# Merging the forward scan and the mixing stage of a hybrid backbone block into one loop over chunks

## The edit

The forward loop and the mixing stage become one loop. In turn cc the scan works on chunk cc, and the mixing steps work on chunks 2 to 5 behind it. TensorE issues the 16 output matmuls of a tile in four blocks of four, each set between two exponent groups; they gather in one PSUM bank (OB), and transposes and scores share another (TB), so the scores are copied to SBUF by ScalarE. Two norm steps move from ScalarE to GpSimd, and the modulation of h2 becomes VectorE work in place, bf16 to bf16. The last four turns of the loop run inside the first half of the FFN (`tail_at`), after its second, fourth, sixth and eighth pair of gate and up columns. The stage signals "scan" and "mix" are gone. To make room in SBUF, z, B and C are written to DRAM once during the backward states and read back by chunk, and the mixed x is written to DRAM and read again by tile for the last residual. h2 and the FFN's hidden values are put into buffers that the scan has freed.

```diff
+    z_d = nc.dram_tensor("z_spill", [128, 16 * 768], BF16, kind="Internal").ap()
+    bc_d = nc.dram_tensor("bc_spill", [128, 16 * 1024], BF16, kind="Internal").ap()
+    x1_d = nc.dram_tensor("x_mixed", [T, D], F32, kind="Internal").ap()
...
+            pool.wait_ge(*z_st.at())
+            pool.wait_ge(*bc_st.at())
+            pool.dma_start(out=wout, in_=wout_d.rearrange("(k p) n -> p k n", p=128)).then_inc(*wo_ld.landed())
+            pool.dma_start(out=woutr, in_=woutr_d.rearrange("(k p) n -> p k n", p=128)).then_inc(*wor_ld.landed())
+            for cc in range(2, LAST + 2):
+                if cc in (13, 16):
+                    pool.wait_ge(*omm.at(7 if cc == 13 else 12, 1))
+                    pool_gate_up(pool, 0 if cc == 13 else 1)
+                pool_step(pool, cc)
...
+        def sp_spill(sp):
+
+            sp.dma_start(out=z_d, in_=z_tok.rearrange("p a b -> p (a b)")).then_inc(*z_st.landed())
+            sp.dma_start(out=bc_d, in_=BC.rearrange("p a b c -> p (a b c)")).then_inc(*bc_st.landed())
+            sp.wait_ge(*bc_st.at())
+            sp.wait_ge(*z_st.at())
...
+        def sp_x_again(sp, c):
+            if c == 2:
+                sp.wait_ge(*btr.at(order_b[-1]))
+            if c >= 5:
+                sp.wait_ge(*x1_st[c % 3].at(c - 3))
+                sp.wait_ge(*ns.at(c - 3))
+            sp.dma_start(out=xr[c % 3], in_=x_d[(c - 2) * 128:(c - 1) * 128, :]).then_inc(*x_in[c % 3].landed(c))
+
+        def sp_x_mixed(sp, c):
+            sp.wait_ge(*res.at(c))
+            sp.dma_start(out=x1_d[(c - 2) * 128:(c - 1) * 128, :], in_=xr[c % 3]).then_inc(*x1_st[c % 3].landed(c))
+
...
         def pe_scores(pe, cc):
-            t0 = (cc - 2) * 128
-            if cc >= 4:
-                pe.wait_ge(*wmu.at(cc - 2, 3))
+
+            pe.wait_ge(*bc_ld[cc % 3].at(cc))
+            if cc >= 5:
+                pe.wait_ge(*ynT.at(cc - 3))
+            elif cc >= 3:
+                pe.wait_ge(*scp.at(cc - 1))
             for g in range(4):
-                ins = pe.matmul(PB(SC[cc % 2])[:, g * 128:(g + 1) * 128], lhsT=xbcBC[:, g, t0:t0 + 128], rhs=xbcBC[:, 4 + g, t0:t0 + 128],
+                ins = pe.matmul(PB(TB)[:, g * 128:(g + 1) * 128], lhsT=bcr[cc % 3][:, g, :], rhs=bcr[cc % 3][:, 4 + g, :],
                                 start=True, stop=True)
             ins.then_inc(*sco.inc(cc))
 
...
+        def pe_out(pe, c, nh, part):
+            i = c - 2
+            if (c, nh, part) == (2, 0, 0):
+                pe.wait_ge(*wo_s.at(5))
+                pe.wait_ge(*wor_ld.at())
+            if part == 0:
+                pe.wait_ge(*ynT.at(c))
+                if nh or c > 2:
+                    pe.wait_ge(*omul.at(*((c, 0) if nh else (c - 1, 1))))
+            for k in range(4 * part, 4 * part + 4):
+                lt = YfT[:, k, i * 128:(i + 1) * 128] if k < 2 else hinB[:, i, (k - 2) * 128:(k - 1) * 128]
+                w = woutr if k < 2 and i >= 8 else wout
+                ins = pe.matmul(PB(OB), lhsT=lt, rhs=w[:, k, nh * 512:(nh + 1) * 512], start=(k == 0), stop=(k == 7))
+            if part == 1:
+                ins.then_inc(*omm.inc(c, nh))
+
+        def pe_xtr2(pe, c):
+            pe.wait_ge(*ns.at(c))
+            if c + 5 <= LAST:
+                pe.wait_ge(*scp.at(c + 5))
+            elif c + 2 <= LAST:
+                pe.wait_ge(*ynT.at(c + 2))
+            else:
+                pe.wait_ge(*h2_a.at(c - 1))
+                pe.wait_ge(*h2_v.at(c - 1))
+            for j in range(8):
+                ins = pe.transpose(out=PBH(TB)[:, j * 128:(j + 1) * 128], in_=xs2[c % 2][:, j * 128:(j + 1) * 128], identity=ident)
+            ins.then_inc(*ntr.inc(c))
+
+        def pe_step(pe, cc):
+            out = 5 <= cc <= LAST + 3
+            if cc <= LAST:
+                pe_expo(pe, cc, 0)
+                pe_off(pe, cc, 0)
+            if 6 <= cc <= LAST + 4:
+                pe_out(pe, cc - 4, 1, 1)
+            if 3 <= cc <= LAST + 1:
+                pe_y(pe, cc - 1, 2)
+            if cc <= LAST:
+                pe_expo(pe, cc, 1)
+            if out:
+                pe_out(pe, cc - 3, 0, 0)
+            if 7 <= cc <= LAST + 5:
+                pe_xtr2(pe, cc - 5)
+            if cc <= LAST:
+                pe_off(pe, cc, 1)
+            if 3 <= cc <= LAST + 1:
+                pe_y(pe, cc - 1, 3)
+            if cc <= LAST:
+                pe_expo(pe, cc, 2)
+            if out:
+                pe_out(pe, cc - 3, 0, 1)
+            if 4 <= cc <= LAST + 2:
+                pe_ytr(pe, cc - 2)
+            if cc <= LAST:
+                if cc < LAST:
+                    pe.wait_ge(*off_v.at(cc, 1, 1))
+                    pe_state(pe, cc, 0, cc % 2, ST)
+                pe_y(pe, cc, 0)
+                pe_expo(pe, cc, 3)
+            if out:
+                pe_out(pe, cc - 3, 1, 0)
+            if cc <= LAST:
+                if cc < LAST:
+                    pe_scores(pe, cc + 1)
+                pe_y(pe, cc, 1)
...
+            for cc in range(2, LAST + 2):
...
                         ins.then_inc(*up.inc(hh, fc, tg))
+                    if hh == 0 and fc in tail_at:
+                        pe_step(pe, tail_at[fc])
+                if hh == 0:
+                    pe.wait_ge(*h2_a.at(LAST))
+                    pe.wait_ge(*h2_v.at(LAST))
+                    pe.wait_ge(*omul.at(LAST, 1))
...
+        def act_scores(act, cc):
+            act.wait_ge(*sco.at(cc))
+            if cc >= 4:
+                act.wait_ge(*wmu.at(cc - 2, 3))
+            act.activation(out=S_s[cc % 2], in_=PB(TB), func=AF.Identity).then_inc(*scp.inc(cc))
...
+        def dve_step(dve, cc):
+            if cc <= LAST:
+                dve_w(dve, cc, 0)
+            if 7 <= cc <= LAST + 5:
+                dve_xs2(dve, cc - 5)
+            if cc <= LAST:
+                dve_off(dve, cc, 0)
+            if 6 <= cc <= LAST + 4:
+                dve_omul(dve, cc - 4, 1)
+            if cc <= LAST:
+                dve_w(dve, cc, 1)
+            if 7 <= cc <= LAST + 5:
+                dve_h2(dve, cc - 5)
+            if cc <= LAST:
+                dve_off(dve, cc, 1)
+            if 3 <= cc <= LAST + 1:
+                dve_y(dve, cc - 1)
+            if 6 <= cc <= LAST + 4:
+                dve_resid(dve, cc - 4)
+            if cc <= LAST:
+                dve_w(dve, cc, 2)
+            if 5 <= cc <= LAST + 3:
+                dve_omul(dve, cc - 3, 0)
+            if cc < LAST:
+                dve_hfwd(dve, cc)
+            if cc <= LAST:
+                dve_w(dve, cc, 3)
```

More of the change, by code:

```diff
@@ L246, in build @@
         rstdy = MF2.alloc([16], F32)
-        junky = MF2.alloc([768], BF16)
+        ssa = MF2.alloc([16, 4], F32)
+        ssb = MF2.alloc([16, 2], F32)
+        ssc = MF2.alloc([16, 4], F32)
+        bcr = [MF2.alloc([8, 128], BF16) for _ in range(3)]
+        zr = [MF2.alloc([768], BF16) for _ in range(3)]
+        S_s = [MF2.alloc([512], F32) for _ in range(2)]
+        woutr = MF2.alloc([2, D], BF16)
+        xs2 = [MF2.alloc([D], BF16) for _ in range(2)]
+        junk = scB.rearrange("p a b -> p (a b)")
+        junko = Arena(arena, 2304, base=256).alloc([512], BF16)
+        MF5 = Arena(arena, off_xbcc, base=off_xbcBC)
+        tt = MF5.alloc([D], F32)
+        xr = [MF5.alloc([D], F32) for _ in range(3)]
+        wout = MF5.alloc([8, D], BF16)
         MF3 = Arena(arena, mark_c, base=off_xbcc)
@@ L268, in build @@
[L268 to L279, removed]
@@ L280, in build, with h2T, half_slot @@
-        wd2 += [MH.alloc([2, 512], BF16) for _ in range(2)]
-        wd2 += [G1.bitcast(BF16)[:, 0:1024].rearrange("p (a b) -> p a b", a=2)]
+        h2x = x_tok[:, 2:18, :].rearrange("p c d -> p (c d)")
+        h2x_kt = h2x.rearrange("p (g k t) -> p g k t", g=4, k=6)
+        def h2T(g, k):
+            return h2x_kt[:, g, k, :] if k < 6 else B_tok[:, 2 + 4 * g + k - 6, :]
+        def half_slot(hh, t):
+            if t < 6:
+                return h2x[:, hh * 6144 + t * 1024:hh * 6144 + (t + 1) * 1024]
+            c0 = 2 + 8 * hh + 4 * (t - 6)
+            return B_tok[:, c0:c0 + 2, :].rearrange("p c d -> p (c d)")
@@ new lines, in bf16_at @@
+        def bf16_at(off, n):
+            return arena[:, off:off + 2 * n].bitcast(BF16)
+        off_hinB, off_hF, off_L, off_ea = off_xbcX, MR1.top, mark_c + 5184, mark_c
+        wgs = [bf16_at(off_hinB + 8192 * t, 2048).rearrange("p (a b) -> p a b", a=8) for t in range(2)]
+        wus = [bf16_at(off_hinB + 8192 * t + 4096, 2048).rearrange("p (a b) -> p a b", a=8) for t in range(2)]
+        hT = [B_tok[:, 4 + 4 * g:6 + 4 * g, :].rearrange("p c d -> p (c d)") for g in range(4)]
+        hT += [bf16_at(off_hF + 2048 * t, 1024) for t in range(3)]
@@ new lines, in build @@
+        hT += [bf16_at(off_L + 2048 * t, 1024) for t in range(5)]
+        hT += [bf16_at(off_ea + 2048 * t, 1024) for t in range(2)]
+        hT += [bf16_at(off_xbcc + 2048 * t, 1024) for t in range(8)]
+        x1r = xr + [tt]
```

(126 more changed lines are left out.)

369 lines of the change are left out of this document (145 added, 224 removed).

## The computation

```python
# latent tokens x (2048, 1024); modulation vectors from c
hx = rms_norm(x) * (1 + cm) + sm
u_f, z, xs, B, C, dt = split(hx @ w_in)           # 256 | 768 | 768 | 512 | 512 | 24
xs, B, C = silu(conv_rows(xs | B | C))            # 7 taps along rows of 64
# two scans (forward and backward) in chunks of 128 tokens, 12 heads of 64, 4 groups, state 128
scores = C @ B^T                                  # per chunk and group, 128 x 128
y_diag = (scores * exp(segment sums)) @ (xs * dt)
y_off  = exp(cumsum) * (C @ h_in);  h = exp(a_end) * h + state(chunk)
y = y_fwd + y_bwd + xs * d_skip
y = rms_norm(y * silu(z), g_ssd)
x = x + gm * rms_norm(concat(fourier_mix(u_f), y) @ w_out)     # "mixing": 1024 -> 1024
h2 = rms_norm(x) * (1 + cf) + sf
x = x + gf * rms_norm((silu(h2 @ w_gate) * (h2 @ w_up)) @ w_down)   # 1024 -> 2816 -> 1024
```

## The kernel as it stood

| | before |
|---|---|
| median of 3 runs | 1238.15 us |
| span of the profiled execution, slowest core (core 7) | 1235.8 us |
| spans of the 8 cores in it | 1225.8 to 1235.8 us |
| mean granted TensorE clock, by core | 0.851 to 0.869 |
| TensorE matmul busy | 1065.8 us, 86% |
| VectorE busy | 502.9 us, 41% |
| ScalarE busy | 415.6 us, 34% |
| GpSimd busy | 281.1 us, 23% |
| TensorE share of the chain that ended last | 71% |

### One profiled run, no edit

The page is one execution under the profiler, slowest core; times in us unless marked ns, Lnnn a source line. Parts: engine busy times, 40 slices in busy tenths (PEclk is TensorE's granted clock), DMA queues, the critical chain, the costliest instruction groups (busy, mean ns, idle before and its releaser), DMA issues.

```text
span 1235.8 us, 18113 instructions; the slowest of 8 cores (1225.8 to 1235.8 us)
## 1 busy us (share of the span) xinstructions
PE 1065.8 (86%) x5853; PEld 532.5 (43%) x5853; DVE 502.9 (41%) x858; ACT 415.6 (34%) x811; POOL 281.1 (23%) x346
## 2 busy tenths in 40 slices
PE   1389999979995569999987766999999999999997
PEld 1244555534454335454543333444444444444443
DVE  3342325565544866565655653222211044222034
ACT  3252224423443535555554574111111021111021
POOL 5020000001101655555541000111202231122101
PEclk9999999989996555555558897999999999999999
DMA  9949265166610000000306323556645489679412
GB/s 211 159 111 138 19 147 56 13 93 86 88 48 18 9 1 2 1 1 2 69 1 137 94 77 52 68 69 79 78 64 76 55 138 177 85 103 133 56 35 119
DMA packets 101584, 91.70 MB, mean 74 GB/s; under 512 B 20632, under 2 KB 90904, under 8 KB 101368
## 3 DMA queue, kind: packets, MB, share of 16 engines
q0 software_dynamic: 90240, 55.63, 35.2%
q1 hardware_dynamic: 11256, 34.93, 8.9%
HBM read 137.39 MB, written 8.78 MB: 118 GB/s over the span
## 4 chain that ended last, share of the span: by engine, by line
PE 71%; DMA 9%; DVE 6%; ACT 6%; issue 5%; POOL 2%; DVEq 0%; ACTq 0%; POOLq 0%; SPq 0%
PE ps L1065 12%; PE ps L1072 12%; PE ps L1097 9%; PE ps L762 7%; DMA arena<-w_in 5%; DMA arena<-w_ada 4%; PE ps L788 4%; PE ps L748 3%; PE ps L937 3%; PE ps L1113 3%; PE ps L936 3%; PE ps L1031 3%; PE ps L962 2%; DVE arena L1580 1%; DVE arena L1587 1%
## 5 line engine op out<-in xcount | busy, mean ns | idle before, releaser
L1065 PE MATMUL ps<-arena 128*128 128x512 bf16 x704 | 168.0, 382 | 4.3 <-SPq L656 3.3
L1072 PE MATMUL ps<-arena 128*128 128x512 bf16 x704 | 166.6, 379 | 0.0
L762 PE MATMUL ps<-arena 128*128 128x512 bf16 (+3 forms) x664 | 143.0, 365 | 15.0 <-DMA arena<-w_in 12.0
L1721 DVE TENSOR_TENSOR arena<-arena,ps 128x512 bf16<-128x512 bf16 x88 | 60.5, 688 | 233.3 <-PE ps L1072 233.3
L1366 ACT ACTIVATE arena<-ps 128x512 bf16<-128x512 f32 x88 | 52.5, 597 | 243.8 <-PE ps L1065 243.8
L1097 PE MATMUL ps<-arena 128*128 128x512 bf16 x528 | 117.8, 383 | 4.1 <-DVE arena L1732 3.1
L1065 PEld LDWEIGHTS ps<-arena 128*128 128x128 bf16 x704 | 69.0, 98 | 88.6 <-issue 6.7
L1072 PEld LDWEIGHTS ps<-arena 128*128 128x128 bf16 x704 | 69.0, 98 | 83.6 <-issue 0.8
L762 PEld LDWEIGHTS ps<-arena 128*128 128x128 bf16 (+1 forms) x664 | 64.5, 99 | 82.6 <-issue 20.8
L1268 ACT ACTIVATE arena<-ps 128x384 bf16<-128x384 f32 x128 | 61.2, 492 | 88.9 <-PE ps L937 88.7
L1602 DVE TENSOR_TENSOR arena<-arena,ps 128x768 bf16<-128x768 bf16 x64 | 61.1, 954 | 73.8 <-ACT arena L1268 73.4
(11 more groups left out here) (184 smaller groups left out, 1478.3 us busy)
## 6 DMA issues: line engine op xcount, KB each, us to landing
arena<-x SPq DMA_DIRECT2D x32, 512.0 KB, 4.8
arena<-w_ada POOLq DMA_DIRECT2D x12, 1024.0 KB, 12.4
arena<-w_gate POOLq DMA_DIRECT2D x22, 512.0 KB, 6.9
arena<-w_up POOLq DMA_DIRECT2D x22, 512.0 KB, 8.9
arena<-w_down POOLq DMA_DIRECT2D x44, 256.0 KB, 5.1
out<-arena SPq DMA_DIRECT2D x16, 512.0 KB, 2.8
arena<-w_in POOLq DMA_DIRECT2D x16, 256.0 KB, 9.7
arena<-dftc SPq DMA_DIRECT2D x8, 256.0 KB, 5.5
```

The source lines that it names most:

```text
L762: ins = pe.matmul(PB(pa)[0:wc, 0:ntok], lhsT=w[:, k, 0:wc], rhs=rhs, start=(k == 0), stop=(k == 7))
L1065: ins = pe.matmul(PB(gb), lhsT=wgs[n % 2][:, k, fi * 128:(fi + 1) * 128], rhs=h2T[:, k, tok0:tok0 + 512], start=(k == 0), stop=(k == 7))
L1072: ins = pe.matmul(PB(ub), lhsT=wus[n % 2][:, k, fi * 128:(fi + 1) * 128], rhs=h2T[:, k, tok0:tok0 + 512], start=(k == 0), stop=(k == 7))
L1721: dve.tensor_tensor(out=hT[:, fc, tg * 512:(tg + 1) * 512], in0=sg[tg], in1=PB(1 if tg == 0 else 3), op=ALU.mult).then_inc(*hid.inc(hh, fc ...
```

## On the chip

The edit cost 3.5% of the run time.

The changed kernel takes 1283.24 us (median of 4 runs, 1280.5 to 1413.44) against 1238.06 us; the ratio is 1.0352, 95% interval 1.0327 to 1.0376. It is slower by 45 us.

The account below looks back on a forecast made before the run. TensorE at the lower clock bounds the old loop; loop and mixing take about 309 us. Merged loop 205, spill 5 and FFN work 13 make 223, or 1152 us; low-clock stretches add about 13: 1165 us, range 1140 to 1228.

Parts of the forecast that it names:

- The old loop is bound by TensorE at the lower clock: Old forward loop: TensorE bounds it, busy 19.17 of 20 us at granted clock 0.50; 197 us for 16 chunks.
- Blocks of 512-column matmuls raise the clock for most of the loop: Merged loop: output projection blocks lift the clock from 0.50, as 512-column matmuls had run at 1.00 before.
- the 13 us set aside for it: Merged loop: stretches at the lower clock were expected to add about 13 us.
- A turn takes 13.3 us, the sum of VectorE's or ScalarE's work and some waits: Full merged turn: VectorE 11.1 or ScalarE 11.4 us, plus score copy, modulation and waits, makes some 13.3 us.
- 11.1 were forecast: VectorE's work per chunk in the merged loop: 7.4 + 3.7 = 11.1 us.
- its strongest way to end slower: Low clock, single projection and transpose banks stretch turns to 20 us, spill delays loop: 1255 us; slower by over 0.5%: 0.07.
- A full turn's 21,248 columns: TensorE's columns per merged turn, 12,032 plus 9,216: 17.7 us at 1.2 GHz, 8.9 us at 2.4 GHz.
- the 205 us forecast for the loop: Merged loop: three short turns of 10.5 us and 13 full ones make 205 us.
- The three first turns, without projection: Start of the merged loop: three short turns, forecast at 10.5 us each.
- The work moved into the FFN costs 13 us: FFN: the projections and transposes moved there from the mixing stage cost 13 us.
- The spill may hold the loop's start by 5 us: Start of the forward loop: the spill to DRAM may delay it by 5 us.
- a clock that stays low: Merged loop with the clock staying at 0.50: a full turn takes 18.4 us, the kernel about 1228 us.

## Review

### Why the prediction was wrong

The forecast was 1165 us (1140 to 1228), with a chance of 0.88 for faster; the kernel takes 1283 us, slower by 45. Its points in turn:

**The old loop is bound by TensorE at the lower clock: held.** TensorE was busy 19.17 of 20 us at a granted clock of 0.50, and the changed kernel shows the same until its first projection block (18.91 of 20 us at 0.50).

**Blocks of 512-column matmuls raise the clock for most of the loop: held in part.** It rose from 0.50 to 0.93 in the window of 500 to 520 us, the first whole one with the blocks, then moved between 0.61 and 0.93 up to 700 us while TensorE was busy 13.9 to 16.3 of 20 us; over the whole loop it was 0.72. With GpSimd's operations narrowed it was 0.83 to 0.91 at 540 to 640 us. What the lower clock cost, against the 13 us set aside for it, was not measured by itself.

**A turn takes 13.3 us, the sum of VectorE's or ScalarE's work and some waits: this step failed.** A turn took 20.6 us, and the merged loop 310.0 us, as long as the forward scan and the mixing stage one after the other (313.5). This is the main cause of the measured outcome, for it leaves nothing to pay for what the change adds: TensorE's idle time in the loop is 78.7 us, where it was 50.2 in the two stages together. VectorE alone was busy 14.7 us a turn where 11.1 were forecast, more than the 13.3 of the whole turn. Three things were missed.

- The sum used VectorE's durations as they were when the stages stood apart. Merged, GpSimd works beside VectorE's mixing operations, which ran while it was idle before, and the product of decay and scores reads the scores from SBUF, since no PSUM bank is left for them. The product went from 954 to 1426 ns, the residual step from 1284 to 2187, the scaling from 747 to 1957: 4.0 us a turn. With GpSimd's four wide operations cut to 64 of 768 columns they went back to 982, 1276 and 752 ns, VectorE's work to 11.3 us a turn, the loop to 259.2 us and the kernel to 1227.9 us, 55 us less. In the loop half of that gain is idle time of TensorE (78.7 to 53.1 us), the other half its busy time (231.3 to 206.1), as the granted clock rose from 0.72 to 0.81. The move of the scores is enough for the product: in the kernel before, it alone made the product 1356 ns and the kernel 1251.1 us instead of 1237.8. The Trainium skill, "SBUF — State Buffer", section "Who interferes with whom", says that a VectorE instruction with two SBUF inputs contends with a GpSimd instruction that reads SBUF, and that one with at most one SBUF input, outside its two-port modes, does not. The traces agree: with one operand in PSUM the product took 953 to 956 ns in all 64 instances beside the same GpSimd work.
- The sum took the waits for small. The two halves of a tile's projection share one bank, which ScalarE squares and VectorE empties, each in its own order, and TensorE waits for this in program order: 60.8 us in the loop. With one block of four matmuls moved to the next turn, directly before the other four of its half, this was 13.9 us and the kernel took 1239.2 us, 44 us less. Most of the wait only moved, to the state copied by ScalarE (13.2 to 47.2 us), while TensorE's busy time fell from 231.3 to some 210 us at a clock of 0.77. The prediction had this wait as its strongest way to end slower, at 20 us a turn with the clock low; the turn came out so with the clock mostly raised.
- The sum let VectorE and ScalarE set the pace, and TensorE's own work was no smaller. A full turn's 21,248 columns were put at 17.7 us at 1.2 GHz and 8.9 at 2.4. By the same count the old chunk's 12,032 columns take 10.0 us at 1.2 GHz, but TensorE was busy 11.8 us with them, so columns alone are too low a measure. In the merged turn it was busy 15.2 us at a clock of 0.73. Its busy time in the loop, 231.3 us, is above the 205 us forecast for the loop, and with GpSimd's operations narrowed it was still 206.1. The three first turns, without projection, took 12.6, 11.5 and 12.9 us and not 10.5.

The gains of the two edits do not add up: with GpSimd's operations narrowed and the block moved the kernel took 1214.9 us, 13 us less than with the first alone. In the loop (254.5 us against 259.2) the wait for the bank fell from 34.1 to 11.3 us, but the one for the state's copy rose from 16.2 to 30.0, and the clock did not rise again (0.78 against 0.81). Why the clock settles there was not tested.

**The work moved into the FFN costs 13 us: mis-sized.** It cost 30.0 us (gate and up of the first half, 153.9 to 183.9 us). The work itself was about as forecast, 14.6 us more of TensorE's busy time (153.9 to 168.5); the other 15.4 us are waits, as in the loop: 12.5 for the output bank and 2.8 at the transposes. With that work put ahead of the FFN the kernel took 1288.1 us, the same within the interval: the loop grew by 33.7 us and the FFN's part fell by 30.1, so the overlap hid next to nothing.

**The spill may hold the loop's start by 5 us: no such delay stands out.** The loop began at 443.3 us on the mean of the eight cores, against 443.1 before, and 2.0 us later on the slowest core. But its counterpart at the other end, the reload of the mixed x, was not in the sum. It made one block of w_up land late, for 12.5 us of TensorE's time (8.1 to 12.8 on the eight cores), and the part after the FFN's first gate and up grew by 18.4 us (14.8 to 18.4 on the eight cores), 4.0 of them busy time, since the granted clock was 0.50 for some us behind the wait. With the reload cut to a sixty-fourth for 12 of 16 tiles that part took 321.7 us against 320.2 before (320.8 to 322.0 on the eight cores), and the kernel 1272.1 and 1267.4 us in two executions. The Trainium skill, "DMA: Bandwidth & Descriptors", section "Queues, rings and completion order", says that each DMA engine takes turns between the queues it has work for; that the reloads on one queue slow the weights on another fits it.

Some smaller sums are off as well: the two old stages take 313.5 us and not 309, and the forecast's own terms give 1223 us and not 1228 for a clock that stays low.

Together, in the two traces: -3.5 us in loop and mixing, +2.0 at its start, +30.0 and +18.4 in the FFN, 46.9 us.

What stays open: with both edits the loop still takes 254.5 us where 205 were forecast. TensorE is busy 209.3 us of it, and waits 30.0 us for ScalarE's copy of the state and 11.3 us for the bank; the clock is 0.78 over the loop, with 0.83 to 0.91 between 540 and 640 us. These were not told apart.

### What to carry to other kernels

Before two stages are merged, ask of each operation what will now run beside it and where its operands will lie: here durations read while VectorE worked alone, or with an operand in PSUM, did not hold once VectorE and GpSimd both read SBUF. The sum of an engine's work is a bound on a merged turn, not an estimate of it; with in-order engines and one buffer between three of them, walk one turn through the order of each engine and see which one arrives late. When that wait is removed, read the idle time of the whole stretch and the granted clock, not the one wait: here most of it turned up at the next signal. And work moved into a stage that TensorE already fills costs at least its own time, while data spilled to make room must be loaded again beside whatever is loaded then.

### What the runs showed of the hardware

- Contention goes both ways. With the scores in SBUF and nothing else of the merge, VectorE's product rose from 954 to 1356 ns on the mean (943 to 3712) and GpSimd's gate from 1641 to 2296 ns, its weighting of x from 1472 to 2099.
- An operation with one tensor operand, in SBUF, was hit as well, and harder: the scaling of 1024 f32 columns to bf16 took 1957 ns beside GpSimd, 752 with GpSimd's operations narrowed, and 747 with GpSimd idle, where the residual step with two tensor operands of that size takes 1284. Operations with one operand in PSUM kept their time (545 ns for 384 columns, 549 before).
- A busier TensorE did not have the higher granted clock here: it was 0.50 at 19.17 of 20 us busy in the old loop, and 0.93 at 13.92 of 20 us once 512-column matmuls ran among the rest.
- In that old loop fewer columns did not make a matmul cheaper: at a granted clock of 0.50, back-to-back matmuls of 384 columns started every 0.43 us, as far apart as the FFN's matmuls of 512 columns did at the same clock behind the late block of w_up.
